# A decoder layer on eight cores: the projections' list of work split into four lists for the order builder

**Profiler page.** How to read it: one execution, slowest core, us unless ns; L and a number is a source line. 1 busy time by engine, 2 the same in 40 slices (tenths; PEclk the granted TensorE clock), 3 DMA queues, 4 the chain that set the end, 5 groups by cost and what they waited for, 6 DMA issues and landing times.

```text
span 2192.7 us, 37042 instructions; the slowest of 8 cores (2166.8 to 2192.7 us)
## 1 busy us (share of the span) xinstructions
PE 1818.6 (83%) x12592; PEld 1098.6 (50%) x12592; DVE 1084.4 (49%) x1864; ACT 819.6 (37%) x1759; POOL 279.5 (13%) x265
## 2 busy tenths in 40 slices
PE   3667857786878778876798699999999999999895
PEld 2445535554655456554343455555464646464552
DVE  4667867674577534554155234333334242423258
ACT  3757857765787654423344100101010101010122
POOL 1011211112332222212000000000000000000100
PEclk9889979997999888976799899999999999999998
DMA  9233461343333416226455677768685767676947
GB/s 202 39 72 49 83 140 37 44 60 49 49 49 49 68 24 113 63 63 98 111 165 118 107 112 90 141 68 134 74 128 73 120 88 111 90 101 103 131 87 267
DMA packets 237851, 206.86 MB, mean 94 GB/s; under 512 B 7251, under 2 KB 222547, under 8 KB 231141
## 3 DMA queue, kind: packets, MB, share of 16 engines
q0 software_dynamic: 168544, 105.45, 39.4%
q1 hardware_dynamic: 69128, 99.05, 15.4%
HBM read 283.49 MB, written 27.75 MB: 142 GB/s over the span
## 4 chain that ended last, share of the span: by engine, by line
PE 60%; ACT 11%; DVE 10%; issue 9%; DMA 7%; POOL 2%; ACTq 0%; DVEq 0%; SPq 0%; POOLq 0%
PE pb L864 19%; PE pb L877 18%; PE pb L835 9%; PE pb L918 4%; DMA wbuf<-w_up 3%; DMA arena<-xall 2%; DVE arena L1187 2%; POOL arena L1925 1%; DVE arena L1477 1%; PE pb L1065 1%; ACT arena L1765 1%; ACT arena L1719 1%; ACT arena L1676 1%; PE pb L1061 1%; ACT arena L1616 1%
## 5 line engine op out<-in xcount | busy, mean ns | idle before, releaser
L835 PE MATMUL pb<-hT,wbuf 128*128 128x388 bf16 (+6 forms) x2688 | 497.0, 331 | 17.3 <-DVE arena L1187 11.8
L864 PE MATMUL pb<-arena,wbuf 128*128 128x347 bf16 (+1 forms) x3072 | 461.0, 314 | 26.4 <-DMA wbuf<-w_up 24.2
L877 PE MATMUL pb<-wbuf,arena 128*128 128x512 bf16 x1920 | 420.5, 379 | 9.6 <-DVE arena L1503 9.6
L864 PEld LDWEIGHTS pb<-arena,wbuf 128*128 128x128 bf16 x3072 | 301.6, 98 | 185.6 <-issue 30.3
L1807 ACT ACTIVATE arena<-pb 128x347 bf16<-128x347 f32 (+1 forms) x192 | 88.4, 460 | 804.5 <-PE pb L864 804.5
L835 PEld LDWEIGHTS pb<-hT,wbuf 128*128 128x128 bf16 x2688 | 264.8, 103 | 150.2 <-issue 50.1
L877 PEld LDWEIGHTS pb<-wbuf,arena 128*128 128x128 bf16 x1920 | 185.6, 98 | 240.8 <-issue 20.8
L1503 DVE TENSOR_TENSOR arena<-arena 128x347 bf16<-128x347 bf16 (+1 forms) x192 | 65.3, 342 | 348.3 <-ACT arena L1807 347.9
L1187 DVE SCALAR_TENSOR_TENSOR arena<-pb,pvec_sb,arena 128x384 f32<-128x384 f32 (+1 forms) x360 | 202.8, 568 | 19.1 <-ACT arena L1594 9.6
L1477 DVE SCALAR_TENSOR_TENSOR arena<-arena,pb 128x512 bf16<-128x512 bf16 x192 | 129.8, 682 | 109.9 <-PE pb L1065 109.5
L1572 DVE TENSOR_TENSOR arena<-arena,pb 128x512 f32<-128x512 f32 x140 | 92.7, 686 | 99.7 <-PE pb L877 99.7
(11 more groups left out here) (253 smaller groups left out, 2077.4 us busy)
## 6 DMA issues: line engine op xcount, KB each, us to landing
wbuf<-w_up POOLq DMA_DIRECT2D x32, 1024.0 KB, 15.0
wbuf<-w_down POOLq DMA_DIRECT2D x30, 1024.0 KB, 11.4
wbuf<-w_in POOLq DMA_DIRECT2D x28, 1024.0 KB, 11.5
arena<-xall SPq DMA_DIRECT2D x24, 1024.0 KB, 9.2
arena<-gcd SPq DMA_DIRECT2D x32, 256.0 KB, 4.3
arena<-st_gdn SPq DMA_DIRECT2D x16, 512.0 KB, 4.2
y_mid<-arena SPq DMA_DIRECT2D x8, 1024.0 KB, 4.7
arena<-st_gdn SPq DMA_DIRECT2D x32, 256.0 KB, 9.1
```

The lines of the kernel that those rows point to most:

```text
L835: ins = e.matmul(out=pb[b["ph"]][:, 0:n], lhsT=wbuf[s["unit"] % NW][:, kc * 256 + s["j"] * 128:kc * 256 + (s["j"] + 1) * 128], rhs=hT[:, k ...
L864: ins = e.matmul(out=pb[b["ph"]][:, 0:s["n"]], lhsT=wbuf[s["unit"] % NW][:, kc * 256 + s["j"] * 128:kc * 256 + (s["j"] + 1) * 128], rhs=hT ...
L877: ins = e.matmul(out=pb[b["ph"]][0:r, 0:n], lhsT=src[:, kc, s["t"] * 128:s["t"] * 128 + r], rhs=w[:, kc * n:(kc + 1) * n], start=(kc == 0) ...
```

**Old kernel.**

| what | value |
|---|---|
| median of 3 runs | 2197.86 us (2194.06 to 2199.7) |
| profiled execution | 2194.49 us, span 2192.7 us on its slowest core |
| TensorE matmul busy | 1818.6 us (83%) |
| VectorE busy | 1084.4 us (49%) |
| ScalarE busy | 819.6 us (37%) |
| GpSimd busy | 279.5 us (13%) |

**Task.**

```python
h = _rmsnorm(x, norm_pre_mix)
proj = h @ w_in                                   # q, k, v | gate | a, b | u
conv = sum(conv_w[j] * xp[:, j:j + L] for j in range(CONV_W))      # 4 taps on q, k, v
qkv = jax.nn.silu(conv); q = _l2norm(q) * 128 ** -0.5; k = _l2norm(k)
beta = sigmoid(b); g = -exp(a_log) * softplus(a + dt_bias)
# per head, in chunks: solve (I + tril(beta k k^T decay)), then the state recurrence
o_a = _rmsnorm(core(q, k, v, g, beta, s0), norm_gdn_out) * silu(gate)
groups[i] = wsum_i / cnt - u                      # trailing windows 2, 4, 8, 16
o_b = einsum('blgc,gcd->blgd', pooled, w_pool) * pool_scale
x = x + _rmsnorm(concat([o_a, o_b]) @ w_out, norm_post_mix)
x = x + _rmsnorm(square(relu(_rmsnorm(x, norm_pre_mlp) @ w_up)) @ w_down, norm_post_mlp)
```

**Change tried.** The list of the projections is cut by kind of step into four lists (`parts`): quarters and weight loads; conv taps; silu with the norm of k; pooling. Row norms and the a/b gates become a list of their own in the second merge, in place of the hand-woven order. `merge` gets all of them beside the delta streams. `needs` gets the waits that the fixed order stood for before: quarters on row norms, on a free accumulator, on earlier pooling; pooling on its blocks and weights. The instructions of each step are unchanged.

```diff
--- before.py
+++ after.py
@@ -209,7 +209,7 @@
                     out.append(("w", u))
                 if kind == "u" and j == 1:
                     for dch in H2:
-                        todo.setdefault((b + 1, 1 + 2 * dch), []).append(("pp", dict(g=h // 2, bi=bi, k=c2(self, "pp", 1), u=s["u"], dch=dch)))
+                        todo.setdefault((b + 1, 1 + 2 * dch), []).append(("pp", dict(g=h // 2, bi=bi, k=c2(self, "pp", 1), u=s["u"], dch=dch, bank=s["bank"])))
                 out.append(("slot", b))
         return out
 
@@ -298,7 +298,7 @@
         self.t = dict(T=0.0, A=0.0, V=0.0, P=0.0)
         self.end = {}
         self.last = last
-        self.users = []
+        self.users, self.taps, self.tail = [], [], set()
 
     def key(self, x):
         k = x[0]
@@ -316,9 +316,17 @@
 
         k = x[0]
         if k == "pq":
-            if x[2] == 0 and len(self.users) >= 3:
-                return [self.users[-3]]
+            s = x[1]
+            if x[2] == 0:
+                tile = (8 if s["part"] else 0) + (9 if s["smp"] else (s["t0"] + s["n"]) // 128) - 1
+                return [("nt", tile, 1)] + ([self.users[-3]] if len(self.users) >= 3 else [])
+            if x[2] == 3 and s["kind"] in KQVN:
+                return [self.taps[-4]] if len(self.taps) >= 4 else []
+            if x[2] == 3 and s["kind"] == "u":
+                return list(self.tail) + ([("pp", 2 * (s["u"] // 2) - 3)] if s["u"] >= 4 else [])
             return []
+        if k == "pp":
+            return [("wp",), ("pq", x[1]["bank"], 3), ("pq", x[1]["bank"] - 1, 3)] + ([("pp", x[1]["k"] - 1)] if x[1]["k"] else [])
         if k[0] == "p" and k != "pp":
             s = x[1]
             b = s["bank"]
@@ -336,7 +344,11 @@
         if k == "na":
             return [("sz", 1, 1)] if x[1] >= 8 else []
         if k == "nt":
-            return [("na", x[1])]
+            return [("na", x[1])] + ([("nt", x[1] - 1 + x[2], 1 - x[2])] if x[1] > 8 or x[2] else [])
+        if k == "ab1":
+            return [("nt", 16 if x[1] else 7, 1)]
+        if k in ("ab2", "ab3"):
+            return [("ab1" if k == "ab2" else "ab2", x[1])]
         if k == "wp":
             return [("gF", 23)]
         if k == "sA":
@@ -418,6 +430,13 @@
         for eng, us in zip(st[1::2], st[2::2]):
             t = self.t[eng] = max(self.t[eng], t + HOP) + us
         self.end[self.key(x)] = t + {"x": 7.0, "s0": 20.0, "s1": 12.0, "sT": 6.0}.get(x[0], 0.0) + (self.t["T"] if x[0] in ("x", "s0", "s1", "sT") else 0.0)
+        if x[0] == "pq" and x[2] == 3 and x[1]["kind"] != "u":
+
+            s = x[1]
+            end = ("pn4" if s["kind"] == "k" else "pm", s["bank"])
+            self.tail.add(end)
+            if s["kind"] in KQVN:
+                self.taps.append(end)
         if x[0] == "pq" and x[2] == 0:
             s = x[1]
             self.users.append({"gate": ("pm", s["bank"]), "u": ("pq", s["bank"], 3)}.get(s["kind"], ("pc3", s["bank"])))
@@ -510,20 +529,24 @@
 
     early = [("s0",)] + [x for h in H2 for x in [("sx", h, q) for q in range(3)] + [("sy", h)]]
     early += [("s1",)] + [("sz", a, q) for a in H2 for q in H2]
-    it += order.merge([slots(allb, 13, 48) + [("x", 8), ("x", 9), ("na", 8), ("na", 9)], early, *streams(0)], [1.0, 0.7, 1.0, 1.0, 1.0])
-
-    nrm = [("hc",)] + pre(8, 17) + pre(9, 17) + pre(10, 17)
-    nrm += weave(slots(allb, 48, 52), pre(11, 17) + pre(12, 17) + pre(13, 17))
-    nrm += weave(slots(allb, 52, 56), pre(14, 17) + pre(15, 17) + pre(16, 17))
-    nrm += weave(slots(allb, 56, 68), abs_(1)) + slots(allb, 68, 84)
-    it += order.merge([nrm, *streams(1)], [1.0] * 4)
-    it += order.merge([slots(allb, 84, 132), *streams(2)], [1.0] * 4)
+
+    def parts(lo, hi):
+
+        sl = slots(allb, lo, hi)
+        own = lambda *names: [x for x in sl if x[0] in names]
+        return [own("pq", "w"), own("pc1", "pc2", "pc3"), own("ps0", "ps1", "ps2", "pm", "pn0", "pn1", "pn2", "pn3", "pn4"), own("pp")]
+
+    it += order.merge([*parts(13, 48)[:3], early + [("x", 8), ("x", 9), ("na", 8), ("na", 9)], *streams(0)], [1.0, 1.0, 1.0, 0.7, 1.0, 1.0, 1.0])
+
+    nrm = [("hc",)] + [x for t in range(8, 17) for x in pre(t, 17)]
+    it += order.merge([*parts(48, 84)[:3], nrm + abs_(1), *streams(1)], [1.0, 1.0, 1.0, 0.4, 1.0, 1.0, 1.0])
+    it += order.merge([*parts(84, 132)[:3], *streams(2)], [1.0] * 6)
     late = [("s" + x,) for x in "ABCDEFGHIJ"] + [("sT", 0), ("sT", 1), ("sK",)]
     for t in range(TS):
         late += [("sS", t)] + ([("sT", t + 2)] if t + 2 < TS else [])
     late += [("sL",), ("sM",), ("sN",), ("sO", 0), ("sO", 1)]
-    w3 = slots(allb, 132, 144) + [("wp",)] + slots(allb, 144, 999) + [("wx",)]
-    it += order.merge([w3, late, *streams(3)], [0.85, 1.0, 1.0, 1.0, 1.0])
+    p3 = parts(132, 999)
+    it += order.merge([p3[0] + [("wx",)], *p3[1:], [("wp",)], late, *streams(3)], [0.85, 0.85, 0.85, 0.85, 0.85, 1.0, 1.0, 1.0, 1.0])
     it += [("sP",), ("sQ",)]
     pl.assign()
 
```

**Forecast.** TensorE at granted clock 0.88, together with its waits, was taken to pace 100 to 1100 us, the MLP staying as it is. Savings of 35 + 10 = 45 us gave 2153 us, range 2085 to 2205 us in 8 cases of 10.

**After the run.** New time over old: 1.041, so slower.

The changed kernel takes 2291.48 us (2280.0 to 2293.1 us in the executions compared) against 2198.78 us in the same comparison: 1.041 times the time of before, 95% interval 1.0374 to 1.0445. It is slower by 93 us, outside the range. Executions in which the cores of one die ran at a lower clock are left out of every comparison here; of one experiment (silu back among the quarters) that leaves a single execution, whose time has no interval, but whose slowest cores of each die (2215.5 and 2205.3 us) are near those of the undisturbed die in its four other executions (2200.3 to 2211.0 us).

What follows compares the result with a forecast made beforehand.

Steps and rivals of the forecast that it cites:

- waits of the projections: 100 to 1100 us: row-norm transposes 21.4, pooling matmuls 16.2, column sum of k's norm 14.9, 52 us together; 35 us saved.
- waits of the delta rule: 100 to 1100 us: a lane's next product waits for an eviction late in ScalarE's or VectorE's queue; 10 of 102 us saved.
- No engine is full, 255 us are idle: From 100 to 1100 us TensorE is busy 745 us of 1000, otherwise idle mostly because fixed order puts unready items first.
- A tap or silu that wasn't ready held back the matmuls behind it: In the projections' one list; as separate lists each goes once its input is there; a tenth of 102 us counted.
- The delta rule's three waits: Between 100 and 1100 us, a lane's next product waiting for a late eviction: 49.1 + 35.0 + 18.0 = 102 us.
- The way to a slower kernel that was named: Taps and silu crowd the delta rule's eviction queues; 102 us grow by half, projections fall 35: about 2214 us; slower 0.19.
- a term that the forecast left at nothing: TensorE's granted clock, taken as 0.88 from 100 to 1100 us; no change in it was counted.

**Why the prediction was wrong.**

The forecast was 2153 us, faster by 45: 35 us from waits of the projections and 10 from waits of the delta rule. The kernel takes 2291.48 us, 4.1% more than before.

**The main cause: the silu, the norm of k and the conv taps lost their places between the matmul quarters, and in the first 16 chunks a level of the delta rule's solve (two short products, each with its eviction) grew from 7.11 to 9.01 us.** With quarters, taps, silu and norm back in one list, and everything else of the change kept, the kernel took 0.9894 of the time of before (0.9857 to 0.9932; 2171.8 to 2182.1 us). Taking out the taps alone from there raised it to 2217.5 us (one execution); taking out silu and the norm of k as well, which is the change, to 2291.5. So, taken apart in this order, the split costs about 43 us for the taps (2217.5 less 2174.3, the middle of the three executions with one list) and 74 for silu and norm, and the rest of the change gains about 1%. Silu apart with the taps left among the quarters wasn't tried. That the lists' split is the cause is shown by these times; that it acts through the longer level is read from the traces, and one kernel speaks for caution: with all lists as before and only the scheduler's new waits added, the level was 7.61 us and the time that of before.

Point by point:

- *No engine is full, 255 us are idle, and they can be filled.* The idle time was there (TensorE busy 745 us of 1000), but it lay in a chain of short products and evictions, and what fills an engine in the meantime stands ahead of the next link. In one place of the changed kernel 2.06 us of taps in a row stood ahead of an eviction whose product was done, and the last 1.02 of 4.10 us of quarters ahead of a product whose input was there. The old list, one tap and one silu step per quarter, had spaced this filler.
- *The projections' waits fall by two thirds of 52 us, 35 us.* Right in size for the waits: the transposes of the row norms went from 21.4 to 6.7 us, the column sum of k's norm from 14.9 to 11.1, and the pooling matmuls' wait behind VectorE from 16.2 to 0.5, 34.2 us in all. What failed is that waits saved are time saved. The new waits in the scheduler's model, with all lists as before, brought these three from 52.5 to 18.8 us by themselves, and the kernel took 0.9989 of the time (0.9962 to 1.0016), while TensorE's wait for ScalarE's evictions of the solve rose from 49.1 to 62.9 us. The 1% that the kernel gains with quarters, taps, silu and norm in one list comes from giving row norms and pooling lists of their own.
- *A tap or silu that wasn't ready held back the matmuls behind it; as lists of their own each goes as soon as its input is there, a tenth of 102 us saved.* This is the step that failed, and the heaviest. The delta rule's three waits grew from 102.1 to 151.6 us, 48% more, instead of falling by 10. Going as soon as possible is what hurt: with silu and the norm only held until the quarter that they used to follow, their list still their own, the kernel came to 1.0226 of before (1.0175 to 1.0276) instead of 1.041. The reverse rule, quarters never ahead of their silu, gave nothing (1.0378, 1.0316 to 1.0441), and both rules together gave 1.0215. The remaining some 30 us between that and silu's return into the list stay open. One of the three waits, 35.0 us before and 65.4 after, is not that of a lane's next product, as the forecast has it, but that of the transposes of K for a PSUM bank which VectorE's eviction of the solve reads.
- *The way to a slower kernel that was named*, taps and silu going first whenever ready, the 102 us growing by a half, was the right mechanism: the waits grew by 49.5 us while the others fell by 34.2. Its price, 2214 us, was too low, because it priced these waits and nothing else. On core 7 the span grew by 81.8 us, of which 46.2 were the same 12592 matmuls keeping TensorE busy longer at a lower granted clock (from 100 to 1100 us 0.83 instead of 0.88), a term that the forecast left at nothing, and 35.6 idle. It was also only half of the story: when the scheduler counted a tap or silu as ready by TensorE's clock alone, evictions on VectorE started 0.75 us after their product instead of 1.77, but quarters filled the gap ahead of the next product (1.70 us of them instead of 1.17), and the kernel stayed at 1.0241.
- The largest wait of the changed kernel's list, 65.4 us at the transposes of K, was not the cause. With the scheduler told of that wait it fell to 7.8 us, others grew in its place, and the time stayed at 1.0399 of before.

**What to carry to other kernels.**

Where several in-order engines share one static order, steps of low urgency can need a place, not only a condition: taken whenever they were ready, they stood here in the queues ahead of the latency-bound chain's evictions. Split a hand-spaced list by what each part blocks: here row norms and pooling gained 1% as lists of their own, while silu and taps lost 117 us of 2200, 5%. Read the waits by the chain that they delay (time from a product's end to its eviction, and from there to the next product), since an entry in a list of waits can move elsewhere when it is taken away: 65.4 us at one line, and 33.7 us of waits on the projections' side, went here without a gain.

**What the runs showed of the hardware.**

Of core 7's time, longer matmuls at a lower granted clock took 46.2 us more than in the kernel before, and idling 35.6. Against the kernel with quarters, taps, silu and norm in one list and the rest of the change kept, whose span on core 7 is 2153.0 us, the split took 121.5 us: 41.5 in longer matmuls and 80.0 idle. Its page for core 7:

```profile
PE 1823.3 (85%) x12592; PEld 1099.3 (51%) x12592; DVE 1087.6 (51%) x1864; ACT 822.6 (38%) x1759; POOL 279.5 (13%) x265
```

For the blocks that the first merge orders, in the windows in which each kernel does them (before, changed, and one list again with pooling and row norms apart, one fence each):

```profile
107.40:313.20 205.80, 142.18 (x1275) 100.10 (x1274) 147.28 (x278) 144.23 (x322) 39.78 (x33) 0.90 0.47 87
```

```profile
106.80:366.40 259.60, 172.09 (x1327) 118.87 (x1326) 156.00 (x292) 156.55 (x338) 38.98 (x33) 0.78 0.38 71
```

```profile
105.00:321.00 216.00, 151.57 (x1327) 106.28 (x1326) 148.50 (x286) 149.38 (x329) 39.03 (x33) 0.88 0.43 84
```

In these windows the changed kernel and the one with the single list issue 1327 matmuls each, and TensorE is busy 172.09 us in one and 151.57 in the other: a ratio of 1.135, where the granted clocks 0.88 and 0.78 stand as 1.128. The stretch is 43.6 us longer, and 20.5 of them are this. The busy share of TensorE is 66% in the slower and 70% in the other, so little more idling went with a much lower clock. The granted clock is a mean over stretches at 1.2 and at 2.4 GHz; no run changes the clock alone, so which of the gaps lower it stays open.

The Trainium skill, on "TensorE: Matmul & The Clock Gate", section "HAM oscillation — how this bites in real kernels", tells of a kernel whose matmul bursts, with waits for data between them, put the array back to its lower clock again and again. The traces agree in direction: TensorE's idle gaps of over 1 us sum to 73.2 us in the changed kernel's window, where the granted clock is 0.78, and to 48.2 us in that of the kernel with the single list, where it is 0.88.
